# Strassen's products over twelve input chunks of the mixer gates, with one ring place fewer

## The edit

Strassen's algorithm covers twelve chunks of h in place of eight, so each of the seven products has six chunks in place of four, and four chunks stay plain. The first four chunks of the sums of activations stay where they were, and the last two go to new tiles (`gtail`). To make room, three pairs of `merged` are held in place of four, and ring place 7 is not used in the gate stage.

```diff
-PLACES = {"f1": (11,), "tail": (12, 13, 14), "mix": (), "gates": (7,), "f2": (11, 9, 10)}
+PLACES = {"f1": (11,), "tail": (12, 13, 14), "mix": (), "gates": (), "f2": (11, 9, 10)}
...
-    merged = [[sb(f"merged{i}{j}", (128, TO), BF16) for j in range(2)] for i in range(4)]
+    merged = [[sb(f"merged{i}{j}", (128, TO), BF16) for j in range(2)] for i in range(3)]
...
-    gsum = [sb(f"gsum{k}", (128, 4, 128), BF16, base2 + 4 * 2 * 2 * TO + 1024 * i) for i, k in enumerate((1, 2, 4))]
-    G11, G12 = hT[:, 0:4, 128:640], hT[:, 0:4, 640:1152]
-    G21, G22 = hT[:, 4:8, 128:640], hT[:, 4:8, 640:1152]
+    gsum = [sb(f"gsum{k}", (128, 6, 128), BF16, base2 + 3 * 2 * 2 * TO + 1536 * i) for i, k in enumerate((1, 2, 4))]
+    ge1, ge2, ge4 = (sb(f"gtail{k}", (128, 2, 512), BF16, base2 + 3 * 2 * 2 * TO + 3 * 1536 + 2048 * i) for i, k in enumerate((1, 2, 4)))
+    G11, G12 = hT[:, 0:6, 128:640], hT[:, 0:6, 640:1152]
+    G21, G22 = hT[:, 6:12, 128:640], hT[:, 6:12, 640:1152]
...
# TensorE
-                    gate_product(m, what, 0, [(a[:, 0:4], G11)], True)
+                    gate_product(m, what, 0, [(a[:, 0:6], G11)], True)
...
-                    gate_product(m, what, 2, [(s1, gt1)], True)
+                    gate_product(m, what, 2, [(s1, (gt1, ge1))], True)
...
-                    gate_product(m, what, 3, [(u[:, 8:16], hT[:, 8:16, 640:1152])], True)
+                    gate_product(m, what, 3, [(u[:, 12:16], hT[:, 12:16, 640:1152])], True)
...
-                    gate_product(m, what, 0, [(s2, gt2)], False)
+                    gate_product(m, what, 0, [(s2, (gt2, ge2))], False)
...
-                    gate_product(m, what, 2, [(s4, G22), (a[:, 8:16], hT[:, 8:16, 640:1152])], False)
+                    gate_product(m, what, 2, [(s4, G22), (a[:, 12:16], hT[:, 12:16, 640:1152])], False)
...
-                    gate_product(m, what, 0, [(u[:, 0:4], G12)], False)
+                    gate_product(m, what, 0, [(u[:, 0:6], G12)], False)
...
-                    gate_product(m, what, 1, [(a[:, 4:8], G21), (a[:, 8:16], hT[:, 8:16, 128:640])], True)
+                    gate_product(m, what, 1, [(a[:, 6:12], G21), (a[:, 12:16], hT[:, 12:16, 128:640])], True)
...
-                    gate_product(m, what, 0, [(u[:, 4:8], gt4), (u[:, 8:16], hT[:, 8:16, 128:640])], False)
+                    gate_product(m, what, 0, [(u[:, 6:12], (gt4, ge4)), (u[:, 12:16], hT[:, 12:16, 128:640])], False)
...
# VectorE
-                e.tensor_tensor(out=s1, in0=u[:, 0:4], in1=u[:, 4:8], op=ALU.add).then_inc(*up("wsg", (m, 1)))
+                e.tensor_tensor(out=s1, in0=u[:, 0:6], in1=u[:, 6:12], op=ALU.add).then_inc(*up("wsg", (m, 1)))
...
-        e.tensor_tensor(out=gt1, in0=pairs(G12, 2), in1=pairs(G11, 2), op=ALU.subtract).then_inc(*up("tsg", 1))
+        e.tensor_tensor(out=gt1, in0=pairs(G12[:, 0:4], 2), in1=pairs(G11[:, 0:4], 2), op=ALU.subtract)
+        e.tensor_tensor(out=ge1, in0=G12[:, 4:6], in1=G11[:, 4:6], op=ALU.subtract).then_inc(*up("tsg", 1))
...
-                        if mp >= 4 and mm == 0 and tb == 0:
-                            e.wait_ge(*at("wo", ("wo", mp - 4, 15, 1)))
+                        if mp >= 3 and mm == 0 and tb == 0:
+                            e.wait_ge(*at("wo", ("wo", mp - 3, 15, 1)))
```

More of the change, by code:

```diff
@@ L964, in gate_product @@
                     out = banks[b]
-                    if len(src.shape) == 4:
-                        out = out.rearrange("p (a b) -> p a b", a=src.shape[2])
-                    o = e.matmul(out, w[:, kc, :], src[:, kc], start=first and i == 0, stop=i == n - 1, skip_group_check=not first)
+                    col = src[:, kc] if type(src) is not tuple else src[0][:, kc] if kc < 4 else src[1][:, kc - 4]
+                    if len(col.shape) == 3:
+                        out = out.rearrange("p (a b) -> p a b", a=col.shape[1])
+                    o = e.matmul(out, w[:, kc, :], col, start=first and i == 0, stop=i == n - 1, skip_group_check=not first)
                     i += 1
@@ L1041, in output @@
             summed("wo", ("wo", mp, m, tb),
-                   [(tiles["wo", jj], merged[mp % 4][jj][:, tb * 512:(tb + 1) * 512]) for jj in range(2)], m, 512, turn())
+                   [(tiles["wo", jj], merged[mp % 3][jj][:, tb * 512:(tb + 1) * 512]) for jj in range(2)], m, 512, turn())
         for m in range(NCH):
@@ L1052, in pe @@
                 summed("wo", ("wo", "t", tb, m),
-                       [(t[j - 2 * OUT], merged[j // 2 % 4][j % 2][:, tb * 512:(tb + 1) * 512]) for j in range(2 * OUT, 16)],
+                       [(t[j - 2 * OUT], merged[j // 2 % 3][j % 2][:, tb * 512:(tb + 1) * 512]) for j in range(2 * OUT, 16)],
                        m, 512)
@@ L1836, in gate_sum @@
                     e.wait_ge(*at("gate", ("p6", m - 1)))
-                e.tensor_tensor(out=s2, in0=s1, in1=a[:, 0:4], op=ALU.subtract).then_inc(*up("wsg", (m, 2)))
+                e.tensor_tensor(out=s2, in0=s1, in1=a[:, 0:6], op=ALU.subtract).then_inc(*up("wsg", (m, 2)))
             elif k == 4:
@@ L1841, in gate_sum @@
                     e.wait_ge(*at("gate", ("p3", m - 1)))
-                e.tensor_tensor(out=s4, in0=a[:, 4:8], in1=s2, op=ALU.subtract).then_inc(*up("wsg", (m, 4)))
+                e.tensor_tensor(out=s4, in0=a[:, 6:12], in1=s2, op=ALU.subtract).then_inc(*up("wsg", (m, 4)))
             else:
-                e.tensor_tensor(out=u[:, 0:4], in0=a[:, 0:4], in1=u[:, 0:4], op=ALU.subtract).then_inc(*up("wsg", (m, 3)))
+                e.tensor_tensor(out=u[:, 0:6], in0=a[:, 0:6], in1=u[:, 0:6], op=ALU.subtract).then_inc(*up("wsg", (m, 3)))
         def pairs(t, b):
@@ L1851, in vector @@
         e.wait_ge(*at("ov", (1, 7)))
-        e.tensor_tensor(out=gt1, in0=pairs(G12, 2), in1=pairs(G11, 2), op=ALU.subtract).then_inc(*up("tsg", 1))
+        e.tensor_tensor(out=gt1, in0=pairs(G12[:, 0:4], 2), in1=pairs(G11[:, 0:4], 2), op=ALU.subtract)
+        e.tensor_tensor(out=ge1, in0=G12[:, 4:6], in1=G11[:, 4:6], op=ALU.subtract).then_inc(*up("tsg", 1))
         e.wait_ge(*at("tsg", 1))
-        e.tensor_tensor(out=gt2, in0=pairs(G22, 2), in1=gt1, op=ALU.subtract).then_inc(*up("tsg", 2))
+        e.tensor_tensor(out=gt2, in0=pairs(G22[:, 0:4], 2), in1=gt1, op=ALU.subtract)
+        e.tensor_tensor(out=ge2, in0=G22[:, 4:6], in1=ge1, op=ALU.subtract).then_inc(*up("tsg", 2))
         normalize(1, 7)
@@ L1858, in vector @@
         for kc in range(4):
-            o = e.tensor_tensor(out=gt4[:, kc].rearrange("p (a b) c -> p a b c", a=2),
+            e.tensor_tensor(out=gt4[:, kc].rearrange("p (a b) c -> p a b c", a=2),
                                 in0=G21[:, kc].rearrange("p (a b c) -> p a b c", a=2, b=2),
                                 in1=gt2[:, kc].rearrange("p a (b c) -> p a b c", b=2), op=ALU.subtract)
-        o.then_inc(*up("tsg", 4))
+        e.tensor_tensor(out=ge4, in0=G21[:, 4:6], in1=ge2, op=ALU.subtract).then_inc(*up("tsg", 4))
         e.wait_ge(*at("modc", (7, NCH - 1)))
@@ L1914, in gates @@
                     if i:
-                        if mp >= 4 and mm == 0 and tb == 0:
-                            e.wait_ge(*at("wo", ("wo", mp - 4, 15, 1)))
+                        if mp >= 3 and mm == 0 and tb == 0:
+                            e.wait_ge(*at("wo", ("wo", mp - 3, 15, 1)))
                         e.wait_ge(*at("gm", (what, m)))
-                        e.tensor_tensor(out=merged[mp % 4][mm][:, tb * 512:(tb + 1) * 512], in0=gt_t[0], in1=gt_t[1],
+                        e.tensor_tensor(out=merged[mp % 3][mm][:, tb * 512:(tb + 1) * 512], in0=gt_t[0], in1=gt_t[1],
                                         op=ALU.add).then_inc(*up("merged", (mp, mm, tb)))
```

## What the kernel has to compute

```python
h = modulate(rms_norm(x, g_mix[l]), mod[:, 3], mod[:, 4])
z = h @ w_in[l]                                   # D_MODEL = 2048
u_pool, q, k, v, ga, gb = jnp.split(z, split_idx, axis=-1)   # ga, gb: 2048 wide
y_pool = multiscale_pool(u_pool, ...) @ w_pool_up[l]
y_attn = swa_sink_attention(q, k, v, ...) @ w_attn_up[l]
merged = jax.nn.sigmoid(ga) * y_pool + jax.nn.sigmoid(gb) * y_attn
x = x + mod[:, 5] * (merged @ w_o[l])
# then the second FFN
```

## Where the time went without the edit

| | |
|---|---|
| time, median of 3 runs | 2599.7 us (2598.79 to 2600.9) |
| the profiled execution: time, and span of the slowest core | 2600.87 us, 2599.2 us (core 3) |
| spans of the eight cores | 2580.6 to 2599.2 us |
| TensorE busy over the whole | 2440.0 us, 94% |
| gate stage on core 3 | 1342 to about 1731 us |
| TensorE busy from 1417 to 1625 us | 208.00 of 208.00 us, 965 products |
| VectorE busy in the same stretch | 147.89 us |
| DMA share in the same stretch | 0.45 |
| weight sums of the gates (gsum) | 16 columns, 4 each, 0.42 us each |
| VectorE waiting for a gb tile | 0.9 us in all, 3 times, 0.3 us the longest |

### One profiled run, no edit

One profiled execution on the slowest core, in us unless ns is written; L12 is line 12 of the kernel. 1 busy time (PEld: TensorE's weight loads), 2 busy tenths in 40 slices (PEclk: granted clock), 3 DMA queues, 4 the chain that ended last, 5 costly groups with the idle time before them and its releaser, 6 DMA issues.

```text
span 2599.2 us, 47466 instructions; the slowest of 8 cores (2580.6 to 2599.2 us)
## 1 busy us (share of the span) xinstructions
PE 2440.0 (94%) x15075; PEld 1375.9 (53%) x15075; DVE 1662.4 (64%) x2760; ACT 827.2 (32%) x1527; POOL 643.6 (25%) x782
## 2 busy tenths in 40 slices
PE   0678999999999999999989999999999999999999
PEld 0356667767777777546544444444444444444444
DVE  0355767767777776462775777547585767768586
ACT  2345334434334443365641111126211111121210
POOL 0058455555555553001110000000000000000000
PEclk9789999999999999999989999999999999999999
DMA  9998767777667766339954444543455455444554
GB/s 228 168 151 137 108 112 121 117 115 122 118 120 125 123 122 119 58 79 165 163 99 67 77 86 80 90 82 57 81 90 90 75 98 88 82 82 83 96 90 154
DMA packets 72526, 280.56 MB, mean 108 GB/s; under 512 B 8160, under 2 KB 8800, under 8 KB 69472
## 3 DMA queue, kind: packets, MB, share of 16 engines
q0 software_dynamic: 68832, 257.46, 59.1%
q1 hardware_dynamic: 3456, 20.07, 2.1%
HBM read 526.53 MB, written 8.39 MB: 206 GB/s over the span
## 4 chain that ended last, share of the span: by engine, by line
PE 80%; DMA 9%; issue 4%; DVE 3%; ACT 2%; POOL 2%; DVEq 0%; ACTq 0%; POOLq 0%
PE ps L697 19%; PE ps L542 17%; PE ps L967 12%; PE ps L703 9%; DMA ring<-w_ada 9%; PE ps L558 9%; PE ps L825 4%; PE ps L528 4%; PE ps L650 2%; DVE xT_s L1441 1%; POOL acc L1972 1%; ACT hT L1108 1%; ACT prod L1142 1%; PE ps L516 0%; PE ps L686 0%
## 5 line engine op out<-in xcount | busy, mean ns | idle before, releaser
L1441 DVE SCALAR_TENSOR_TENSOR xT_s<-ps,der,xT_s 128x512 f32<-128x512 f32 (+2 forms) x984 | 659.1, 682 | 223.6 <-PE ps L558 66.6
L1972 POOL TENSOR_TENSOR acc<-prod,acc 128x512 f32<-128x512 f32 x280 | 367.4, 1312 | 341.9 <-ACT prod L1142 323.9
L558 PE MATMUL ps<-act,ring 128*128 128x384 bf16 x1728 | 329.5, 326 | 0.2
L542 PE MATMUL ps<-hT,ring 128*128 128x288 bf16 x2064 | 287.7, 288 | 9.9 <-DVE act L1519 3.8
L1142 ACT ACTIVATE prod<-ring,scf 128x512 f32<-128x512 bf16 x300 | 208.7, 715 | 112.6 <-DMA ring<-w_ada 92.3
L542 PEld LDWEIGHTS ps<-hT,ring 128*128 128x128 bf16 x2064 | 202.5, 99 | 76.5 <-issue 13.8
L697 PE MATMUL ps<-hT,ring 128*128 128x512 bf16 x1008 | 233.7, 379 | 0.2
L558 PEld LDWEIGHTS ps<-act,ring 128*128 128x128 bf16 x1728 | 167.6, 98 | 87.8 <-issue 0.9
L1959 POOL DMA_DIRECT2D ring<-w_f_gu x176 | 95.9, 545 | 469.5 <-PE ps L697 261.4
L542 PE MATMUL ps<-f1t,f1s 128*128 128x288 bf16 x1376 | 186.7, 286 | 0.0
L1631 DVE TENSOR_TENSOR half<-half,ps 128x512 f32<-128x512 f32 x126 | 86.3, 685 | 156.1 <-PE ps L697 155.9
(11 more groups left out here) (206 smaller groups left out, 3323.5 us busy)
## 6 DMA issues: line engine op xcount, KB each, us to landing
ring<-w_f_gu POOLq DMA_DIRECT2D x176, 512.0 KB, 6.6
ring<-w_ada POOLq DMA_DIRECT2D x112, 512.0 KB, 8.2
ring<-w_f_down POOLq DMA_DIRECT2D x88, 512.0 KB, 6.9
ring<-w_ada POOLq DMA_DIRECT2D x16, 1024.0 KB, 20.4
xT_s<-xT SPq DMA_DIRECT2D x4, 2304.0 KB, 39.2
ring<-w_ga POOLq DMA_DIRECT2D x16, 512.0 KB, 5.2
ring<-w_gb POOLq DMA_DIRECT2D x16, 512.0 KB, 6.6
ring<-w_up POOLq DMA_DIRECT2D x16, 512.0 KB, 5.2
```

The lines of the kernel that those rows point to most:

```text
L542: o = e.matmul(banks[b][:, 0:288], w[:, kc, :], src[:, kc, 288 * r:288 * r + 288], start=first and kc == 0, stop=kc == 7, skip_group_check ...
L558: o = e.matmul(banks[b][:, 0:384], tile[:, 512 * jj + 128 * (m % 4):512 * jj + 128 * (m % 4) + 128], act[(GD * (t // 4) + jj) % 8][:, b0:b ...
L1441: e.scalar_tensor_tensor(out=xT[:, m, b0:b1], in0=banks[b][:, 0:b1 - b0], scalar=gate_v[gate][:, m:m + 1], in1=xT[:, m, b0:b1], op0=ALU.mu ...
L1972: e.tensor_tensor(out=accb if kc == 15 else acc, in0=prod[kc % 2], in1=acc, op=ALU.add).then_inc(*up("acc", micro))
```

## Expected

TensorE was taken as the bound in the gate stage. From 2599.7 us, 6.9 us of saved products come off and 3.2 us of stalls are added: 2596.0 us, between 2592.4 and 2600.3.

## Measured

The edit hardly moved the run time (+0.29%).

The ratio of the changed kernel to the one before is 1.0029, with a 95% interval of 1.0019 to 1.0039: slower by 7.5 us of 2599, between 5 and 10. (The plain median of all its runs, 2609.55 us against 2598.15, holds executions in which a whole die ran at a lower clock; the ratio leaves them out.) The profiled execution took 2606.27 us, with a span of 2604.4 us on core 0; the cores lie between 2587.0 and 2604.4 us.

What follows compares the result with a forecast made beforehand.

Steps and rivals of the forecast that it cites:

- The gain: Gate stage, TensorE: 60 to 58 products a gate column, thirty-two fewer at 0.216 us, 6.9 us saved, all on the path.
- The mechanism in the stage: Columns after 3, 5, 7 and 9: gb lands third, VectorE's first weight sum starts 2.3 us later, TensorE's banks empty late.
- the longer sums fit into the idle time of the other columns: Gate columns without the late load: VectorE's idle time takes up the longer sums, so they cost nothing.
- Its size: Gate stage: the attention product waits 0.8 us for the bank of the second addition; at four places 3.2 us.
- the two lags of VectorE: Column with late gb: sum starts 2.3 us later, four sums together 0.5 us longer; VectorE 2.8 us behind.
- The end of the stage: End of the gate stage, before the w_o products: the forecast's sum has no term for it.
- The other side: Gate stage: late gb stalls TensorE the full 2.8 us at four places, 11.2 us, giving 2604.0; slower by over 0.2%: 0.08.
- the estimate of 0.13 us more: VectorE in the gate stage: each of a column's four sums, 0.42 us, grows by about 0.13 us, together 0.5.

## Looking back

### Why the prediction was wrong

The cause of the measured outcome is the ring place given up. With that place alone taken away from the old kernel the time rose by a ratio of 1.0043 (1.0031 to 1.0056); with it back in the changed kernel the ratio to the old one was 0.9976 (0.9966 to 0.9985). The change itself is 1.0029 (1.0019 to 1.0039). The prediction was 2596.0 us, 3.7 us less than the 2599.7 before, within 2592.4 to 2600.3. Measured were about 7.5 us more than before, an estimate of 2607 us on the same base. Two steps failed: the stall within the stage was sized too small, and a second stall, at the end of the stage, was not looked for.

- **The gain: right.** Thirty-two products at 0.216 us were put at 6.9 us. With the place back the gate stage went from 388.0 to 381.1 us in the mean of the cores, and the full 6.9 came through in the stage.
- **The mechanism in the stage: right.** The prediction said that with seven places gb would be third of three loads in columns 4, 6, 8 and 10, that the first weight sum of VectorE would wait for it, and that TensorE would stall on the four banks behind. VectorE waited four times, 12.1 us in all against 0.9 before (slowest cores). It also held that the longer sums fit into the idle time of the other columns, and that the pair of `merged` given up is not waited for.
- **Its size: wrong, by more than half.** It was put at 0.8 us at each of four places, 3.2 us. The stage lost 7.5 us (388.6 in place of the 381.1 with the place back), 1.9 at each. In column 6 the sum began 11.6 us after the start of the column, not 8.6 as before: 2.9 us later where 2.3 were reckoned, as gb took 9.7 us to land and not the 9.2 of the up tile. Then the lag was charged only against the bank of one product near the end of the column, the attention product. The changed trace has four stalls in that column, 1.9 us, and the first stands right behind the late sum: the sum began at 1499.64 us, and the w_o products at 1501.01 had already waited for an addition to x. They reuse the banks of a pair whose additions stand behind the sum. The reckoning also left out that TensorE comes to the products behind p4 sooner by 0.43 us, as two products fewer stand between p3 and the up projections.
- **The late load and the change act together.** The longer sums and shorter groups of products alone cost TensorE nothing (381.1 us with the place back, 380.7 with only gb loaded ahead of ga). The late load in the old kernel costs 2.5 us (390.5 against 388.0). Both together cost 7.5. That the prediction added the two lags of VectorE fits this. Which share belongs to the longer sums and which to the products moved, no run shows.
- **The end of the stage: missed, and the larger error.** The prediction followed the ring through columns 3 to 10 and stopped there; the end of the stage stood in its sum with nothing, and no reason was given. The traces show 5.5 us lost there in the means and 6.7 on core 0. In the stage itself the error is 4.3 us (7.5 in place of 3.2). Six w_o tiles must all be there when the stage ends. With eight places w_o 14 and 15 take the places freed at the end of column 14 and after p2 of column 15; with seven they take those freed after p2 and after p4 of column 15. On core 0 both were issued from 1722.54 us, and the last group of the stage ended at 1728.24. TensorE began again at 1733.59, 5.35 us later, and lost another 1.3 us at the lower clock. With the loads of w_o 14 and 15 left out, gap and slow products vanish (gap 3.9 to 0.2 us, products 48.4 to 46.6 in the means; 0.2 is the last product of the stage itself), and the 823 us after that stay as they were.
- **The other side** had a chance of 0.08 and was described as a larger stall in the four columns alone, 11.2 us in all and 2604.0 us. The stall there came to 7.5; no way through the end of the stage was named.

The sum as it came, from core 3 before to core 0 after: gate stage 388.2 to 388.1 us, gap 0.2 to 5.6, w_o products 46.6 to 47.9. Together they are 6.5 us more, which is inside the measured interval of 5 to 10. (The two spans differ by 5.2 us only: core 0 began the stage 2.0 us sooner than core 3 had, at 1339.9 us, and took 0.6 us longer after it.) The 6.9 us of saved products were lost again in the stage, and the end of the stage made the kernel slower.

The step down of the clock can be read in the same trace. After the 5.35 us in which TensorE did nothing the granted clock was 0.67 in the mean of the next 5 us. The weight loads at 1733.97, 1734.39 and 1734.82, one for each product, stand 0.43 us apart, twice the 0.216 of full rate: that is the level of 1.2 GHz, and from 1736.43 on they stand 0.216 apart, at 2.4 GHz. In the Trainium skill, "TensorE: Matmul & The Clock Gate", section "Wait — 56ns, not 53.3ns?", matmuls of 512 columns start 426.7 ns apart at 1.2 GHz and 215.7 ns apart at 2.4 GHz; this trace agrees with both.

### What to carry to other kernels

A buffer given up is not priced by how busy DMA is on average (0.45 here): write down for each tile which release lets its load go, before and after, to the very end of the stage, and compare the issue time plus the landing time in a burst (5, 8 and 9.7 us here) with its first use. Where loads are issued in a burst, order them by when they are needed: swapping ga and gb was worth 7.9 us of stall in the stage. A gain that comes in small pieces on the bounding engine, here 0.43 us a column, is soon lost when a late tile holds up the in-order engine that empties its banks: here 1.9 us in each of four columns took back all of the 6.9 us.

### What the runs showed of the hardware beside this

- The last two w_o loads, issued as one pair, landed at different speeds on different cores of the same execution. Core 1 issued at 1713.38 us and TensorE went on at 1721.43, 8.05 us later; core 0 issued at 1722.54 and went on at 1733.59, 11.05 later. Core 0 moved 159 GB/s from 1726 to 1732 us, core 1 213 from 1716 to 1719.5. The four cores that start the gate stage last (0, 3, 5, 7) have gaps of 5.0 to 5.6 us, the four others 2.2 to 2.6. They are also the later ones of the pairs 0 and 1, 2 and 3, 4 and 5, 6 and 7. The profiles of the other two kernels in which the last w_o tiles came late have the same split by pairs: 4.2 to 4.8 us against 1.9 to 2.1 with the place alone taken away, 4.5 to 5.3 against 2.1 to 2.8 with gb loaded first. In the latter kernel core 6 starts the stage later than core 5 (1330.2 and 1328.6 us) and yet has the short gap, being ahead of its neighbour, core 7. This points to the order within a pair and not to the start by itself. That the neighbour's loads for the second FFN slow the late core down fits this, but no run took it apart. It matters, as the late cores set the time.
- GpSimd issued w_o 14 only at 1722.54 us, though the products that free its place ended near 1719.4; the profile has 12.32 us of "issue" before it and no releaser. In the kernel before it was the issue of the same tile, w_o 14, that came late: at 1713.85 us, where column 14 had ended near 1710.5. It delays the pair in all eight cores alike, and its cause stays open.
- A bf16 sum of VectorE took 0.42 us for 512 columns and 0.55 for 768, so the estimate of 0.13 us more was right.
